# A decoder trunk on eight cores: new PSUM places for gate and up, a copy moved ahead of a tap, and no filler matmuls at the start

### Which function is being tuned?

```python
h = rms_norm(x, norm_mix)
b_a, c_a, u_a, u_p, q_x, g_a, g_p, g_x = split(h @ w_in)         # 8 x 1024 columns
y_a = (b_a * causal_dwconv3(c_a * u_a, conv_w)) @ w_conv_out
y_p = grouped(multiscale_causal_pool(u_p), w_pool) * pool_scale
y_x = cross_attention(q_x, rms_norm(mem, norm_mem), w_kv) @ w_xattn_out
x = x + (sigmoid(g_a)*y_a + sigmoid(g_p)*y_p + sigmoid(g_x)*y_x) @ w_out
h = rms_norm(x, norm_ffn)
x = x + (silu(h @ w_gate) * (h @ w_up)) @ w_down                 # 2816 hidden columns
return rms_norm(x, norm_final)
```

### What does the change do?

Three things. (1) The 20 filler matmuls between the first transposes, and the constant that they read, are left out. (2) In the C pairs the sums for block 4 go to the temporary tile T5 instead of two atoms of the arena, so that the wait for the store of x1 moves from block 4 to block 5; and ScalarE copies P1 and keeps P5 of block 4 ahead of the tap of block 3 instead of behind it. (3) In gate and up, the places go by role: the two banks of the accumulated pair are 0, 1 and 2, 3 in turn, and the third bank is 4 or 5 in the first half and 6 or 7 in the second; before, the three were 0, 1, 2 and 3, 4, 5 in turn. The third bank of the down pairs moves from 2 and 3 to 4 and 5.

```diff
--- before.py
+++ after.py
@@ -255,7 +255,6 @@
     V_A, V_PT, V_M = (mT, PT), (PT, mT), (mT, PT)
     wx = [kT[:, :, :].rearrange("p k t -> p (k t)"), vT[:, :, :].rearrange("p k t -> p (k t)")]
     grow, ones = T[0][0:1, 0:D], T[1][0:1, 0:P]
-    wb = T[4][:, 0:512].bitcast(BF16)
 
     def xs(i):
         return atoms(8 + 2 * i, 2).bitcast(F32)
@@ -374,7 +373,7 @@
     def pair_sum(q, j, n):
         k = ("T1", "T2", "T3", "T4").index(n)
         if q == "C":
-            tile = T[5][:, 0:TM].bitcast(BF16) if 1 <= j < 4 else atoms(38, 2)
+            tile = T[5][:, 0:TM].bitcast(BF16) if 1 <= j < 5 else atoms(38, 2)
         else:
             tile = atoms(32 if q == "X" else 34, 2)
         return tile[:, k * 512:(k + 1) * 512]
@@ -421,10 +420,6 @@
             for (o, l, r, s0, s1) in mms:
                 ins = engine.matmul(o, l, r, start=s0, stop=s1)
             return ins
-
-        def warm(n):
-            matmuls([(bank(7), wb[:, 0:P], wb[:, 0:512], True, True) for _ in range(n)]).then_inc(
-                *done("start_ps", ("warm", steps.count.get("start_ps", 0))))
 
         def transposed(product, user, rows, b=None):
             b = room(product, 1, b)
@@ -645,8 +640,8 @@
                     x_plain(1, 1), False)
 
         def gate_up(hf, c, between):
-            s, e_, b = ("gu", hf, c), wx[c % 2], 3 * (c % 2)
-            bA, bC, bY = b, b + 1, b + 2
+            s, e_ = ("gu", hf, c), wx[c % 2]
+            bA, bC, bY = 2 * (c % 2), 2 * (c % 2) + 1, (6 if hf else 4) + c % 2
 
             def ws(o):
                 return lambda k: rg(s, o + k * P, o + (k + 1) * P)
@@ -712,7 +707,7 @@
             down_product(p, "P2", banks.base[("dA", p)], act_block(2 * p, 1), lambda m: d_block(1, m, 0), False)
 
         def down_p5(p):
-            room(("dY", p), 1, (2, 3)[p % 2])
+            room(("dY", p), 1, (4, 5)[p % 2])
             banks.put(("dC", p), (1, 7)[p % 2], 1)
             pe.wait_ge(*at("d T1", KD - 1))
             pe.wait_ge(*at("d S1", p))
@@ -761,16 +756,10 @@
             b = room(("gain", nb), 1)
             matmuls([(bank(b), ones, grow[:, nb * 512:(nb + 1) * 512], True, True)]).then_inc(
                 *done("start_ps", ("gain", nb)))
-        pe.wait_ge(*at("warm data"))
-        warm(4)
         tile(0)
-        warm(1)
         tile(1)
-        warm(5)
         tile(2)
-        warm(8)
         tile(3)
-        warm(2)
         first_c(0, 0)
         first_c(1, 0)
         tile(4, 2)
@@ -951,7 +940,7 @@
             if i >= 2:
                 act.wait_ge(*at("probabilities", hf, i - 2))
             elif hf == 1:
-                act.wait_ge(*(at("CU", 1, 3) if i else at("CP4", 3)))
+                act.wait_ge(*(at("CU", 1, 3) if i else at("CP4", 4)))
             else:
                 act.wait_ge(*at("a normed", 0))
             for h in range(4):
@@ -1091,11 +1080,14 @@
             keep_pair_c(j)
             if j < 3:
                 o_norm(3 * j)
+            else:
+                pair_keep("C", 4)
             tap0(1, j)
             if j < 3:
                 o_norm(3 * j + 1)
         for j in range(4, 8):
-            pair_keep("C", j)
+            if j > 4:
+                pair_keep("C", j)
             pair_keep_2("C", j)
             if j > 4:
                 softmax(1, 2 * (j - 4) - 1)
@@ -1268,7 +1260,6 @@
             dve.wait_ge(*at("gain", nb))
             engine.tensor_copy(out=gBs[0][:, nb * 512:(nb + 1) * 512], in_=bank(banks.base[("gain", nb)])).then_inc(
                 *done("take_dve", ("first gain", nb), ("emptied", ("gain", nb))))
-        engine.memset(T[4][:, 0:512], 0.5).then_inc(*done("take_dve", ("warm data",)))
         dve.wait_ge(*at("first gain", 1))
         a_norm(0)
         a_norm(1)
@@ -1421,7 +1412,7 @@
                 dve.wait_ge(*at("b normed", NT - 1))
             elif q == "C" and j == 1:
                 dve.wait_ge(*at("A+P", 0, 7))
-            elif q == "C" and j == 4:
+            elif q == "C" and j == 5:
                 dve.wait_ge(*at("x1 stored", 0, NT - 1))
                 dve.wait_ge(*at("normed", "o", NT - 1))
             elif j >= 1:
```

### What did one profiled run look like?

How to read it: one execution, slowest core, us unless ns; L and a number is a source line. 1 busy time by engine, 2 the same in 40 slices (tenths; PEclk the granted TensorE clock), 3 DMA queues, 4 the chain that set the end, 5 groups by cost and what they waited for, 6 DMA issues and landing times.

```text
span 1088.0 us, 15390 instructions; the slowest of 8 cores (1083.9 to 1088.0 us)
## 1 busy us (share of the span) xinstructions
PE 1051.4 (97%) x5140; PEld 507.0 (47%) x5236; DVE 711.6 (65%) x958; ACT 401.6 (37%) x682; POOL 79.1 (7%) x153
## 2 busy tenths in 40 slices
PE   6999999999999998999999999999999999999997
PEld 3666555454544443444444434444444444444443
DVE  5545455365677876777889975566646558887564
ACT  5434343424212433444333332244424244444212
POOL 2101100101011010000010010031000000000000
PEclk9999999999999999999999999999999999999999
DMA  8999893388487989243353297589947635551231
GB/s 239 178 186 180 118 231 58 82 171 154 98 139 203 227 194 185 39 81 57 76 117 73 44 187 163 174 169 170 171 111 224 201 78 84 91 86 32 97 136 78
DMA packets 78925, 146.41 MB, mean 135 GB/s; under 512 B 46571, under 2 KB 46571, under 8 KB 78592
## 3 DMA queue, kind: packets, MB, share of 16 engines
q0 software_dynamic: 21456, 77.64, 42.6%
q1 hardware_dynamic: 57392, 67.78, 21.7%
HBM read 185.27 MB, written 23.07 MB: 191 GB/s over the span
## 4 chain that ended last, share of the span: by engine, by line
PE 85%; DVE 5%; issue 4%; ACT 3%; DMA 2%; DVEq 0%; SPq 0%; ACTq 0%
PE ps L422 44%; PE ps L636 23%; PE ps L549 11%; PE ps L700 6%; DVE tmp L1242 2%; ACT tmp L863 2%; DMA arena<-x 1%; DMA x_scr<-arena 1%; DVE tmp L1321 1%; DVE arena L1242 1%; ACT tmp L921 1%; DVE smx L1352 0%; ACT L863 0%; PE ps L435 0%; DVE hb L1245 0%
## 5 line engine op out<-in xcount | busy, mean ns | idle before, releaser
L863 ACT ACTIVATE tmp<-ps 128x512 f32<-128x512 f32 (+4 forms) x224 | 177.2, 811 | 221.4 <-PE ps L422 109.6
L1242 DVE TENSOR_TENSOR tmp<-ps,tmp 128x512 f32<-128x512 f32 (+2 forms) x168 | 141.1, 842 | 130.1 <-PE ps L422 86.4
L422 PE MATMUL ps<-hA,ring 128*128 128x348 bf16 (+4 forms) x1066 | 199.1, 342 | 4.2 <-ACT hA L863 2.5
L422 PE MATMUL ps<-arena,ring 128*128 128x512 bf16 (+1 forms) x822 | 165.6, 354 | 0.7 <-ACT tmp L863 0.2
L422 PEld LDWEIGHTS ps<-hA,ring 128*128 128x128 bf16 x1088 | 105.5, 97 | 92.3 <-issue 4.1
L636 PE MATMUL ps<-hA,ring 128*128 128x512 bf16 x517 | 127.2, 379 | 1.3 <-DVE tmp L1242 0.7
L863 ACT ACTIVATE ps<-ps 128x512 f32<-128x512 f32 x72 | 41.9, 582 | 208.5 <-PE ps L636 143.2
L422 PEld LDWEIGHTS ps<-arena,ring 128*128 128x128 bf16 x832 | 81.4, 98 | 79.2 <-issue 0.4
L1242 DVE TENSOR_TENSOR arena<-tmp 128x1024 bf16<-128x1024 f32 x68 | 83.3, 1226 | 48.3 <-ACT tmp L863 45.1
L422 PE MATMUL ps<-arena 128*128 128x512 bf16 x470 | 104.5, 379 | 0.6
L1242 DVE TENSOR_TENSOR tmp<-tmp 128x1024 f32<-128x1024 f32 (+7 forms) x68 | 75.1, 1104 | 17.3 <-ACT tmp L863 11.0
(11 more groups left out here) (143 smaller groups left out, 1120.2 us busy)
## 6 DMA issues: line engine op xcount, KB each, us to landing
ring<-w_in POOLq DMA_DIRECT2D x48, 512.0 KB, 13.6
ring<-w_gate_up POOLq DMA_DIRECT2D x44, 512.0 KB, 7.1
arena<-x SPq DMA_DIRECT2D x32, 512.0 KB, 8.4
tmp<-x_scr SPq DMA_DIRECT2D x24, 512.0 KB, 4.3
x_scr<-arena SPq DMA_DIRECT2D x16, 512.0 KB, 7.1
out<-tmp SPq DMA_DIRECT2D x15, 512.0 KB, 2.8
arena<-w_down POOLq DMA_DIRECT2D x11, 512.0 KB, 33.0
ring<-w_kv POOLq DMA_DIRECT2D x8, 512.0 KB, 18.7
```

The source lines that it names most:

```text
L422: ins = engine.matmul(o, l, r, start=s0, stop=s1)
L863: return engine.activation(out=out, in_=in_, func=func, **kw)
L1242: return engine.tensor_tensor(out=out, in0=in0, in1=in1, op=op)
```

### How long did it take before?

| | |
|---|---|
| time, median of 3 runs (lowest, highest) | 1091.86 us (1091.6, 1092.08) |
| the profiled execution: its own time, span of its slowest core | 1089.54 us, 1088.0 us |
| spans of the eight cores | 1083.9 to 1088.0 us |
| TensorE busy | 1051.4 us (97%) |
| VectorE busy, ScalarE busy | 711.6 us (65%), 401.6 us (37%) |
| TensorE's share of the chain that ended last | 85% |
| VectorE's, ScalarE's and the DMAs' share of it | 5%, 3%, 2% |

### Faster or slower?

New time over old: 0.9946, so faster.

The kernel with the change took 1086.6 us (median of 6), the kernel before 1091.9 us beside it: a ratio of 0.9946, 95% interval 0.9931 to 0.9961, which is 5.9 us faster, between 4.3 and 7.5. In some executions, of the kernel before as well, one die runs slower (two of the six after took over 1160 us), so the ratios, and the times in the table of experiments, are of the undisturbed executions alone; the median of the other four after is 1085.5 us. The forecast was 1089.4 us, 2.5 us faster.

A forecast was written before the change was run, and what follows sets the result against it. TensorE, busy for 97% of the span, was taken to bound the kernel. Start +2.0, block 4 -3.5 and gate and up -1.0 summed to -2.5 us, so 1089.4 us, with a range of 1086.5 to 1094.0 us.

The forecast's parts named there:

- Taking away the waits of 0.48 and 3.26 us: Block 4 of the C pairs: another tile and the earlier copy remove nearly all TensorE waiting, minus 3.5 us.
- The store of x1: Block 4 of the C pairs: VectorE's sums wait for a store ending at 410.49 us; tap and copy follow.
- the first real matmuls: Start: without fillers the first 16, 2.89 us, run mostly at the lower level, up to 5.8 us; 2.0 us charged.
- The strongest way to the other side: Clock stays low through broken work up to 31 us and beyond, costing 9 us instead of 2; about 1096 us.
- The bank for the third product: Start of gate and up, first half: bank 4 is free earlier, removing most of a 1.17 us wait, minus 1.0 us.
- no change in the steady state: Gate and up: each role still alternates between two places, so nothing changes there.

### Why was the prediction wrong: the clock behind the gap was left out?

The main cause of the gain is ScalarE's order of work in one block. Before, the copy that TensorE needed stood in ScalarE's queue behind a convolution tap that wasn't ready (ScalarE idle for 2.57 us ahead of it), so TensorE waited 3.26 us, and on five of eight cores its granted clock then fell to half for some microseconds. With that order changed alone the kernel was 0.35% faster (ratio 0.9965, 0.9953 to 0.9977), about 3.8 of the change's 5.9 us.

1. Taking away the waits of 0.48 and 3.26 us was priced at 3.5 us. The place and the direction were right, and the term was mis-sized: it counted the idle time and put the slower pace of the matmuls behind it at nothing. This is the step that failed. On the core that the prediction read (core 2), four matmuls behind the wait took up to 1.91 us in place of 1.03 us; from the first product of the C pairs to the attention scores behind block 4 that core needed 78.49 us, and 73.43 us with the change: 5.06 us. Of these, 3.4 us are waiting, about as forecast, and 1.7 us are the pace: 5.14 us from the first matmul behind the wait to the scores, against 3.45 us on a core whose clock stayed up. So this term explains 1.6 us of a miss of 3.4 us (2.5 forecast, 5.9 measured). On the same core the start cost 1.3 us in place of 2.0 and gate and up gained 1.2 us in place of 1.0, which explains 0.9 more; the last 0.9 us lie within the measurement's uncertainty (4.3 to 7.5 us) and were not traced. That the clock fell because of the idle time was shown by filling it: with 12 repeated matmuls in the wait, and the copy as late as before, the clock stayed up on all eight cores and the kernel was 0.18% (2.0 us) faster.

The Trainium skill, page "TensorE: Matmul & The Clock Gate", section "HAM oscillation — how this bites in real kernels", describes this for waits on a DMA: the wait drops the array to half clock, and the work behind it starts slow. The trace agrees in part: the granted clock was 0.59 over 4.2 us behind the gap on core 2, but three of the eight cores kept theirs at 1.00, and the first four matmuls behind the wait were slow on cores 4, 5 and 6 (1.86 to 1.87 us) and still quick on cores 2 and 7 (1.02 us).

2. The store of x1 was read as what holds VectorE's sums back, with the tap and the copy behind them. As a reading of what came last on VectorE that was right (its sums waited 4.29 us, until the store was done); as a cause it was not. With the sums in another tile, and nothing else changed, they started 0.66 us earlier, TensorE still waited 3.19 us, and the time did not move measurably (ratio 0.9992, 0.998 to 1.0004). With the copy moved alone and the store's wait kept, TensorE's waits in that block were 0.52 us or less. The new tile had another holder, the last product of block 3, that let go at almost the same time as the store.

3. Without fillers the first real matmuls were expected to run at the lower level, for 2.0 us lost. Right, and a little high by the traces: the first 16 matmuls of the projections took 5.25 us in place of 2.89 us on the slowest core, and the start became longer by 1.4 us there, 1.1 us on the median core. With the fillers alone left out the kernel was 0.17% slower, 1.9 us (0.7 to 3.1). The strongest way to the other side, that the clock stays low beyond the broken work, did not come: by the next eight matmuls it was up.

The Trainium skill, same page, section "What's actually happening", says that half rate is the array's default and that activity releases it. The trace agrees: transposes of eight matmuls take 1.01 us up to 18 us and 0.61 us from 29 us on.

4. The bank for the third product was expected to be free earlier at the start of gate and up, for 1.0 us, with no change in the steady state. Right: the wait of 1.17 us went, gate and up of the first half became 1.3 us shorter, that of the second half stayed at 133.68 us, and with the places alone changed the kernel was 0.14% faster (0.9986, 0.9977 to 0.9995).

The four parts by themselves (fillers, tile of the sums, order of the copy, places) come to +0.17 - 0.08 - 0.35 - 0.14 = -0.40%, the whole change to -0.54% (-0.69 to -0.39): about the sum, with no sign that the parts help each other beyond the uncertainty. What the new tile is worth on top of the new order was not measured. That the range, whose lower end was 1086.5 us, held the time of 1086.6 us by 0.1 us is luck: it was set by the terms as they stood, and the clock's part would have moved all of it down.

### What carries over to other kernels?

Where TensorE waits for some microseconds, read on past the wait: if the same matmuls take up to twice as long behind it, the gap costs more than it shows, and cores differ in it. Where an engine in order waits, look at what stands behind the waiting instruction in its queue: here a ready copy behind an unready tap held TensorE up; moving it gained 0.35%, and a new tile for the data alone nothing measurable. Before a buffer is changed to avoid one wait, look at who last held the new one.

### What did the runs show of the hardware that was not expected?

- Behind a wait of about 3 us the granted clock fell to half on some cores and not on others of the same execution: on five of eight in the kernel before, on six or seven in kernels with the same wait (2.83 to 3.31 us), on none where no wait was longer than 0.63 us. With the new tile for the sums alone all eight cores waited 3.19 to 3.23 us, and seven clocks fell. The slower pace cost 1.4 to 3.0 us behind the wait (4.82 to 6.40 us up to the attention scores, against 3.45).
- The granted clock's column does not show the start: it reads 1.00 over 18.0 to 20.2 us, where a transpose of eight matmuls took 1.01 us in place of the 0.61 us later, and 0.99 over 20.2 to 25.4 us, where 16 matmuls took 5.25 us in place of 2.89. At the start the pace of equal matmuls is the better witness.
- In some executions one core waits up to 2.4 us more for a DMA that transposes; this moved the slowest core's span by about as much as the smaller parts of this change.
